# Input activations and latent-key weights fetched in eight joint transfers, opening products of zeros left out, and one copy moved in ScalarE's order, in a decoder layer on eight cores

**Profile.** One profiled execution on the slowest core, in us unless ns is written; L12 is line 12 of the kernel. 1 busy time (PEld: TensorE's weight loads), 2 busy tenths in 40 slices (PEclk: granted clock), 3 DMA queues, 4 the chain that ended last, 5 costly groups with the idle time before them and its releaser, 6 DMA issues.

```text
span 610.2 us, 6614 instructions; the slowest of 8 cores (603.0 to 610.2 us)
## 1 busy us (share of the span) xinstructions
PE 563.6 (92%) x2591; PEld 360.7 (59%) x2591; DVE 517.3 (85%) x473; ACT 409.3 (67%) x342; POOL 0.2 (0%) x4
## 2 busy tenths in 40 slices
PE   7899989999999979999999999989898899889683
PEld 6885665466765545665666666555655455556452
DVE  4697977756768989999998999888897888989987
ACT  4559864744567677687767777767666676666674
POOL 0000000000000000000000000000000000000000
PEclk9999998999999999999999999999899999999998
DMA  8999999999959999999999999999999999999992
GB/s 272 319 340 338 347 328 335 343 343 340 310 174 332 344 342 345 347 313 339 344 347 342 350 318 344 343 346 344 345 320 349 330 350 344 342 330 331 347 322 79
DMA packets 30591, 198.59 MB, mean 325 GB/s; under 512 B 3531, under 2 KB 4572, under 8 KB 7454
## 3 DMA queue, kind: packets, MB, share of 16 engines
q1 hardware_dynamic: 30272, 197.91, 95.9%
q10 hardware_dynamic: 288, 0.26, 0.1%
HBM read 197.64 MB, written 0.52 MB: 325 GB/s over the span
## 4 chain that ended last, share of the span: by engine, by line
DMA 36%; PE 34%; DVE 20%; ACT 5%; SPq 2%; issue 2%; DVEq 0%; ACTq 0%
PE psum L539 26%; DMA raw<-in_w_gate_up 16%; DVE wl L394 15%; DMA raw<-in_w_down 8%; DMA raw_more<-in_w_gate_up 5%; DMA raw<-in_w_mix 5%; ACT wh L389 4%; SPq L481 2%; DMA raw<-in_x_all 2%; PE psum L671 1%; PE psum L647 1%; PE psum L838 1%; DVE y L1392 1%; PE psum L631 1%; PE psum L648 1%
## 5 line engine op out<-in xcount | busy, mean ns | idle before, releaser
L394 DVE TENSOR_TENSOR wl<-raw,wh 128x2048 fp32r<-128x2048 f32 (+4 forms) x184 | 376.0, 2062 | 77.1 <-ACT wh L389 75.8
L389 ACT CAST wh<-raw 128x2048 fp32r<-128x2048 f32 (+4 forms) x184 | 314.7, 1726 | 141.2 <-PE psum L539 54.7
L539 PE MATMUL psum<-wh,x1h 128*66 128x512 f32 x352 | 139.6, 397 | 6.5 <-DVE wl L394 4.8
L539 PE MATMUL psum<-wl,x1h 128*66 128x512 f32 x352 | 138.6, 394 | 0.0
L539 PE MATMUL psum<-wh,x1l 128*66 128x512 f32 x352 | 137.7, 391 | 0.0
L838 PE MATMUL psum<-wh,acts 128*128 128x512 f32 x172 | 71.9, 418 | 9.2 <-DVE wl L394 9.0
L539 PEld LDWEIGHTS psum<-wh,x1h 128*66 128x66 f32 x352 | 48.0, 136 | 46.4 <-issue 8.5
L838 PE MATMUL psum<-wl,acts 128*128 128x512 f32 x172 | 68.9, 401 | 0.0
L539 PEld LDWEIGHTS psum<-wh,x1l 128*66 128x66 f32 x352 | 48.1, 137 | 33.2
L539 PEld LDWEIGHTS psum<-wl,x1h 128*66 128x66 f32 x352 | 48.0, 136 | 29.5
L539 PE MATMUL psum<-wh,xth 128*66 128x512 f32 (+1 forms) x160 | 64.3, 402 | 0.0
(11 more groups left out here) (182 smaller groups left out, 418.9 us busy)
## 6 DMA issues: line engine op xcount, KB each, us to landing
raw<-in_w_gate_up SPq DMA_DIRECT2D x76, 1024.0 KB, 30.0
raw<-in_w_down SPq DMA_DIRECT2D x35, 1024.0 KB, 32.3
raw<-in_w_mix SPq DMA_DIRECT2D x24, 1024.0 KB, 32.2
raw<-in_w_out SPq DMA_DIRECT2D x14, 1024.0 KB, 17.9
raw_more<-in_w_gate_up SPq DMA_DIRECT2D x12, 1024.0 KB, 31.8
raw_more<-in_w_down SPq DMA_DIRECT2D x6, 1024.0 KB, 30.8
raw<-in_w_q SPq DMA_DIRECT2D x4, 1024.0 KB, 24.6
raw<-in_w_uq SPq DMA_DIRECT2D x3, 1024.0 KB, 32.1
```

Source lines behind the costliest of these rows:

```text
L389: nc.scalar.copy(wh[:, s % SPLIT, a:b], raw_of(s)[:, a:b]).then_inc(split_hi, 1)
L394: nc.vector.tensor_tensor(wl[:, s % SPLIT, a:b], raw_of(s)[:, a:b], wh[:, s % SPLIT, a:b].bitcast(F32), ALU.subtract).then_inc(split_lo, 1)
L539: ins = pe.matmul(dst, v(k), w[:, k, :], start=(first and k == 0 and q == 0), stop=(last_ and k == 3 and q == 2))
```

**Old kernel.**

| | us |
|---|---|
| median of 3 executions | 612.52 (612.33 to 612.68) |
| the profiled execution | 612.02 |
| its span, slowest core (core 7) | 610.2 |
| spans of the eight cores | 603.0 to 610.2 |
| PE busy, core 7 | 563.6 (92%) |
| DVE busy, core 7 | 517.3 (85%) |
| ACT busy, core 7 | 409.3 (67%) |
| DMA, mean over the span | 325 GB/s of 198.59 MB |

**Reference program.**

```python
h = x @ w_in                                   # 512 x 2048 times 2048 x 3904
c_q, c_kv, k_r, gate_b, gate_c, x_c = split(h) # 512, 256, 64, 1024, 1024, 1024 columns
q = rms_norm(c_q, q_norm_g) @ w_uq             # 8 heads x (128 + 64)
kv = rms_norm(c_kv, kv_norm_g) @ w_ukv         # 8 heads x (128 + 128)
attn = causal_attention([q_nope, rope(q_rope)], [k_nope, rope(k_r)], v)
conv = gate_b * causal_dwconv(gate_c * x_c, conv_w)
x = layer_norm(ALPHA * x + concat(attn, conv) @ w_out)
g, u = split(causal_dwconv(x @ w_gate_up, ffn_conv_w))
out = layer_norm(ALPHA * x + (silu(g) * u) @ w_down)
```

**Modification.** Three edits, all in the first hundred microseconds.

1. **Joint transfers.** The host lays x and the key weights side by side: stage s holds two blocks of 512 columns of x and 320 of weights, 2 x 832 columns (`KV_UNIT`). Eight stages of 832 KiB take the place of four of 1024 KiB and four of 640 KiB; the bytes are the same. The first two stages come in two pieces each, one block a piece. PE waits for, and releases, one stage where it took a pair. Own columns are copied per stage, 8 copies of 136 columns on ACT and on DVE instead of 4 of 272.
2. **No zeros.** `WARM_FIRST` is 0.
3. **The copies of turned queries** move from j = 6 to j = 5 on ACT, from behind the cast of m9 to ahead of it.

```diff
-EARLY = 4
+EARLY = 2
-X_STAGES = (S_KV, S_KV + 2, S_KV + 4, S_KV + 6)
+KV_UNIT = SEQ + KV_WIDE
-FIRST_CUTS = {0: (0, 1, 2, 4), 1: (0, 1, 2, 4), 2: (0, 2, 4), 3: (0, 2, 4)}
-WARM_FIRST = 16
+FIRST_CUTS = {s: (0, 2, 4) for s in range(EARLY)}
+WARM_FIRST = 0
...
+        def units(v, s):
+            return v[:, s % SPLIT, 0:2 * KV_UNIT].rearrange("p (k n) -> p k n", n=KV_UNIT)
...
@@ split_high (split_low likewise)
-            if s - SPLIT in X_STAGES:
-                nc.scalar.wait_ge(xt_hi, X_STAGES.index(s - SPLIT) + 1)
+            if S_KV <= s - SPLIT < S_Q:
+                nc.scalar.wait_ge(xt_hi, s - SPLIT - S_KV + 1)
...
@@ sync
-            for g in range(EARLY // 2):
-                for n in range(len(pieces(S_KV + 2 * g))):
-                    load_piece(S_KV + 2 * g, n, x_all[g])
-                    load_piece(S_KV + 2 * g + 1, n, w_kv[g])
-            for g in range(EARLY // 2, 4):
-                load(S_KV + 2 * g, x_all[g])
-                load(S_KV + 2 * g + 1, w_kv[g])
-                if g == EARLY // 2:
+            for g in range(8):
+                load(S_KV + g, x_kv[g])
+                if g == 5:
...
@@ tensor
-            for g in range(4):
-                s = S_KV + 2 * g
...
-                last.then_inc(stage_used, 2)
+            for s in range(S_KV, S_Q):
+                high, low = units(wh, s), units(wl, s)
+                for k in range(2):
+                    wait_split(2 * k, s)
...
+                last.then_inc(stage_used, 1)
...
@@ scalar
-            for s in range(S_KV, S_KV + 6):
-                after(s)
-                if s in (S_KV + 1, S_KV + 3):
-                    own_high((s + 3) // 2)
+            for g in range(8):
+                after(S_KV + g)
+                if g + SPLIT < 8:
+                    own_high(g + SPLIT)
...
-                if j == 6:
+                if j == 5:
                     act.wait_ge(q_turned, 1)
                     for n in range(2):
                         act.copy(qnt[:, n * 4 * ROWS:(n + 1) * 4 * ROWS],
...
+def with_weights(xt, w):
+    v = np.concatenate([xt.reshape(4, P, 2, 2, SEQ), w.reshape(4, P, 2, 2, KV_WIDE)], axis=4)
+    return np.ascontiguousarray(v.transpose(0, 2, 1, 3, 4).reshape(8, P, 2 * KV_UNIT))
```

More of the change, by code:

```diff
@@ L351, in length @@
         def length(s):
-            return 4 * KV_WIDE if S_KV <= s < S_Q and (s - S_KV) % 2 == 1 else STAGE
+            return 2 * KV_UNIT if S_KV <= s < S_Q else STAGE
         def pieces(s):
@@ L363, in pieces_to @@
         def pieces_to(s, n=0):
-            first = s // 2 * 2 if s < EARLY else s
-            before = sum(len(pieces(q)) for q in range(first) if q not in UNSPLIT)
-            return before + (2 * n + s % 2 if s < EARLY else n) + 1
+            return sum(len(pieces(q)) for q in range(s) if q not in UNSPLIT) + n + 1
         def landed(s, n):
@@ L866, in own_high @@
             def own_high(g):
-                s = S_KV + 2 * g
+                s = S_KV + g
                 act.wait_ge(split_hi, pieces_to(s, len(pieces(s)) - 1))
[L870 to L876, removed]
-                own_high(g)
-            for s in range(S_KV, S_KV + 6):
-                after(s)
-                if s in (S_KV + 1, S_KV + 3):
-                    own_high((s + 3) // 2)
-            after(S_KV + 6)
-            after(S_KV + 7)
+                act.copy(xth[:, 2 * g:2 * g + 2, :], own_columns(wh, s)).then_inc(xt_hi, 1)
+            for s in range(SPLIT):
+                split_high(s)
+            for g in range(SPLIT):
+                own_high(g)
+            for g in range(8):
+                after(S_KV + g)
+                if g + SPLIT < 8:
+                    own_high(g + SPLIT)
             after(S_Q)
@@ L1100, in _, with after_keys @@
             dve.memset(eps[:, 1:2], RMS_EPS).then_inc(set_up, 1)
[L1103 to L1106, removed]
             def own_low(g):
-                s = S_KV + 2 * g
+                s = S_KV + g
                 dve.wait_ge(split_lo, pieces_to(s, len(pieces(s)) - 1))
-                dve.tensor_copy(xtl[:, 4 * g:4 * g + 4, :], own_columns(wl, s)).then_inc(xt_lo, 1)
-            for g in range(EARLY // 2):
+                dve.tensor_copy(xtl[:, 2 * g:2 * g + 2, :], own_columns(wl, s)).then_inc(xt_lo, 1)
+            def after_keys(g):
+                after(S_KV + g)
+                if g + SPLIT < 8:
+                    own_low(g + SPLIT)
+            for s in range(SPLIT):
+                split_low(s)
+            for g in range(SPLIT):
                 own_low(g)
-            after(S_KV)
-            after(S_KV + 1)
-            own_low(2)
+            after_keys(0)
+            after_keys(1)
             steps = [0]
@@ L1134, in _ @@
             step(dve.tensor_tensor(turns_lo, turns, turns_hi, ALU.subtract))
-            after(S_KV + 2)
-            after(S_KV + 3)
-            own_low(3)
+            after_keys(2)
+            after_keys(3)
             parts = two_pi_parts()
@@ L1141, in _ @@
                 if size == parts[2]:
-                    after(S_KV + 4)
-                    after(S_KV + 5)
+                    after_keys(4)
+                    after_keys(5)
                 for n in counts:
@@ L1149, in _ @@
             assert steps[0] == N_ANGLE, steps
-            after(S_KV + 6)
-            after(S_KV + 7)
+            after_keys(6)
+            after_keys(7)
             for g in range(4):
@@ L1558, in laid_out @@
             "consts": consts, "masks": masks, "positions": pos,
-            "x_all": tiled(x[0][key_order(core)].T, "group"),
+            "x_kv": with_weights(tiled(x[0][key_order(core)].T, "group"), w_kv),
             "x_rows": np.ascontiguousarray(mine[BACK:]), **shared})
     return maps
-ORDER = ["consts", "masks", "vectors", "positions", "x_rows", "x_all", "w_q", "w_kv", "w_uq", "w_uk", "w_uv",
+ORDER = ["consts", "masks", "vectors", "positions", "x_rows", "x_kv", "w_q", "w_uq", "w_uk", "w_uv",
          "w_mix", "w_out", "w_gate_up", "w_down", "kv_gain", "ln2_g", "ln2_b"]
```

27 lines of the change are left out of this document (11 added, 16 removed).

**Outcome.** New time over old: 0.994, so faster.

The changed kernel takes **608.93 us** (median of five executions) against 612.52 us before; the ratio is **0.994, with a 95% interval of 0.9913 to 0.9967**. Four of the five lie between 608.25 and 610.27; in the fifth, 643.68, the cores of one die ran at a lower granted clock, and such executions enter no ratio here. The forecast was 609.1. The profiled execution took 608.45 us, span 606.7, where the sum of the prediction's steps says 608.6. But on core 4, by which that sum goes, two terms were wrong by 1.5 us each and in opposite directions, and core 7, forecast to end at 606.6, ended at 602.1. So the total alone shows little.

A forecast was written before the change was run, and what follows sets the result against it. The first scores' start, held by PE's path and early transfers, was taken to set each core's end. Core 4: 97.4 + 509.4 = 606.8, with 1.8 around the span 608.6, median 0.5 above: 609.1 us; range 606.4 to 612.4.

The forecast's parts named there:

- L647's place sets the end: First score products: moving their start moves that core's end almost one for one, 507.7 to 509.4 us behind.
- the hole: Stretch from 150 to 180 us: 7.2 us without transfers on core 7, which earlier first scores shorten.
- The copies' move: Ahead of the latent queries: the 1.93 us wait goes; core 7 gains 3.4 us, core 4 only 0.6.
- The chains of two paths: Before first scores: m1's landing plus 7.85 us gives turning of cq; m10's plus 7.95 or 8.07 ends DVE's copies.
- The joint transfers: First 10 us: 1.8 us regained on core 4, 0.2 on core 7; at most 3.0 and 1.2.
- The prediction's link: Early loads: everything queued behind, m10 too, lands earlier by the regained transfer time, 1.8 us on core 4.
- The zeros: Start of PE: without them first products lose 1.9 us at the lower clock, covered by 3.6 us regained.
- Core 4's distance to the end: First scores to end on core 4: 509.4 us; growth would mean that another stretch sets the end.
- Transfers no quicker: Rival on the early loads: joint transfers gain nothing, the copies alone give 610.9 us; chance 0.20.
- a cold start that lasts: Rival on the opening products: without zeros the clock stays low for six blocks, 9.6 us, end 616.5; chance 0.07.
- another wait at L631: Rival at the latent queries: they wait for something else, perhaps `w_uk`, not the copies; about 612 us; chance 0.05.
- The clock falling in the new wait ahead of L642: Rival at the first scores: the lower clock follows the new wait, 3.2 us back on core 4, 612.3; chance 0.10.

The follow-up runs named there:

- e8: Changed kernel with the copies of latent queries moved from j = 8 to j = 7 on ACT and DVE: ratio 0.9975 to the kernel before.
- e1: Kernel before with only the copies of turned queries moved to j = 5: ratio 0.9961.
- e2: Changed kernel with the zeros (16) and the copies of turned queries back at j = 6: 620.74 us, one counted execution, no ratio.
- e4: Changed kernel with the copies of turned queries back at j = 6: ratio 0.9955 to the kernel before.
- e5: Kernel before with its first four stages loaded whole, runs of 8192 and 5120 bytes: ratio 0.9958.
- e6: Changed kernel with the first two stages in four pieces each, runs of 1664 bytes: ratio 0.9985 to the kernel before.
- e9: Changed kernel, unaltered, run again on another chip: 613.03 us, ratio 0.9933 to the kernel before.
- e11: Changed kernel with the sixteen opening products of zeros put back, on the chip of e9: 611.96 us, ratio 0.9910 to the kernel before.
- e12: Changed kernel with four stages of the fifth chunk of gate and up weights loaded in half, 2.1 MB less: 610.62 us, ratio 0.9890 to the kernel before.

**Why the prediction was right.**

- **L647's place sets the end** (507.7 to 509.4 us behind it). It fits on this chip, 506.2 to 510.9 in the changed kernel, though no run there moved L647 alone. The distance is no constant: on the other chips it was 508 to 522. There the transfers run at 336 or 339 GB/s from 180 to 560 us instead of 340, and the hole that an earlier L647 closes is used up (e8). The prediction's "as long as there is a hole" was the right limit, and the changed kernel is near it: shares of 0.88 to 0.97 from 150 to 180 us. SP's wait for the heads' outputs, which the prediction gave as the reason for the hole, is 9.2 us on core 7 before and after, while the hole went from 7.2 to 1.2 us: the share shows the hole, the length of that wait does not.
- **The copies' move** is right in each step. The wait ahead of L631 is gone (e1 and the changed kernel, all cores), nothing behind it on ACT moved, and L647 waits for L1270 instead, 0.4 to 1.9 us (forecast 0.5 to 2). What it is worth lies mostly in the clock, which cost core 7 3.2 us: with the copies behind m9's cast (before, e2, e4, e5) 9 of 32 cores fell to the lower clock there, with them ahead of it (changed, e1, e6, e9, e11, e12) 3 of 48.
- **A wait that the prediction did not price** is the one ahead of the turning of cq. PE is now there 1.6 to 2.5 us ahead of ACT's copy on every core, where it waited 0 to 0.8 us before. On cores 2 and 6, which wait longest (2.47 and 2.39), the clock falls behind it, as it did on no core before, and the latent queries start at 87.0 and 86.5 us, on the others at 84.4 to 85.3. Core 2:

```profile
55.15 0.46 PE L583 MATMUL psum<-const,res 66*128 66x66 f32 x4 [2.47 <-ACT res L894]
```

```profile
55.00:60.00 5.00, 4.85 (x17) 0.66 1.00 344
```

  The first scores still wait 0.4 and 0.9 us for the copies there, so it cost them nothing directly. In e9 the clock fell so on four cores, and on core 4 PE reached the first scores 0.8 us behind the copies: the cover is thin.
- **The chains of two paths** hold closely. m1's cast plus 7.85 us gives the turning of cq: 46.56 + 7.85 = 54.41 on core 4. m10's cast plus 8.07 us gives the end of DVE's copies: 87.69 + 8.07 = 95.76 (measured 95.75).
- **The joint transfers were mis-sized** on both cores, by the choice to count the second window's loss only and to take the first as "the start itself". On core 4 the whole 3.0 us came back, 1.2 more than the 1.8 in the sum: its first window rose from 47 to 156 GB/s, and L642 stands at 95.85 where 97.4 was forecast. On core 7, where the sum has 0.2 us and 1.2 at most, no bytes came back by 50 us, yet m10 landed 3.6 us earlier, and L642 stands at 93.94 where 97.3 was forecast. The prediction's link, so many bytes, so much earlier, fails there: some 1.2 MB of later loads no longer move ahead of m10.
- **The zeros**: the forecast was that leaving them out costs nothing. No cost is shown and none is excluded (0.23% between e9 and e11, less than its uncertainty). By the prediction's own sign they were not free on core 3, where the turning of cq comes at 54.11, 0.7 us later than before; but m1 was cast 0.7 us later there too (46.26 for 45.58) and PE waited 2.03 us for ACT, so the opening products are not the cause. The first products run at the lower level and cost 0.12 us more each (0.267 apart, then 0.147), eleven of them on core 4 and some nineteen on core 0, 1.3 to 2.3 us against 1.9. These rows of core 4 show it; the window's clock of 1.00 does not:

```profile
7.39 0.47 PE L565 MATMUL psum<-wl,wh 128*128 128x320 f32 x1
7.66 0.47 PE L565 MATMUL psum<-wh,wl 128*128 128x320 f32 x1
...
9.97 0.31 PE L565 MATMUL psum<-wh,wl 128*128 128x320 f32 x1
10.12 0.31 PE L565 MATMUL psum<-wh 128*128 128x320 f32 x1
```

  The cover was PE's waits for splits, at 16 us (e9, e11) and from 25 to 30 us, where core 4 now is busy for 5.00 of 5 us.
- **Core 4's distance to the end** grew from 509.4 to 510.9, and this second error hid the first. The prediction had named such a growth as a sign of being wrong; that the total fits all the same is luck in part. Core 4's clock fell three times after 470 us (0.66 from 470 to 475 and from 545 to 550; before, 1.00 in both). But core 2, whose mean clock is lower still (0.980 against 0.984), ends 508.5 us behind its first scores, so the cause stays open.
- **Other signs.** The first scores were to start at 96 to 98 us on every core; they start at 93.9 to 96.7, on six of eight before 96. The hole was to be less than 5 us, and it is at most 3.6.
- **The rivals.** Transfers no quicker, a cold start that lasts, another wait at L631: refuted by the windows, by L583 at 54 to 55 us, and by e1. The clock falling in the new wait ahead of L642 is real, only rare: not in the changed kernel's first profile, but on one core of e1, e6 and e9. Core 7 of e9:

```profile
97.94 2.51 PE L642 MATMUL psum<-ct,qat 128*106 128x512 f32 x4 [1.95 <-issue]
```

```profile
100.00:105.00 5.00, 5.00 (x12) 0.50 1.00 331
```

  From there to SP's load after the heads' outputs it is 75.84 us instead of 72.68 (core 5 of e9): 3.2 us, the price that the rival named.

**What to carry to other kernels.**

Where transfers fill the whole span, as here, expect an earlier step on the compute side to pay through the hole in the transfers that it closes; read the DMA share of that hole, core by core, and stop counting where it reaches 1. Judge early transfers by GB/s at a full share, on both cores of a pair: before, the starved cores 2 and 4 ended 5.0 and 5.8 us behind their neighbours 3 and 5 (in the two other pairs the clock of the neighbour fell). Bytes moved are not landings: look at the landing of the stage that is waited for. And a compute wait of one or two microseconds is dear less for its length than for the clock it may take down behind it; a step that comes earlier may open another such wait.

**What the runs showed of the hardware.**

- Two cores of a pair need not share evenly: 47 and 109 GB/s in the first 5 us on cores 4 and 5 before, with runs of 1280 and 2048 bytes of two tensors, 156 and 173 with runs of 3328 bytes of one. Run length alone does not do it: with runs of 1664 bytes of one tensor (e6) no core is starved either (119 to 151 GB/s). The Trainium skill (HBM Reference, "Specifications (TRN2)") says that with both cores of a pair streaming each gets about its share of the memory's bandwidth; from 180 us on the rows agree (340 to 342 GB/s on all eight cores after), in the first 10 us before they do not.
- Loads of 4096 bytes out of rows of 8192 were dearer per byte than whole rows (e12): 6.2 us for 2.1 MB at 342 GB/s, and 3.5 us lost beside, which makes some 217 GB/s for these four (an estimate from the window above). The Trainium skill (DMA: Bandwidth & Descriptors, "Why small descriptors are slow (HBM only)") gives a fixed cost of some three cycles per packet beside 32 bytes a cycle, which would be about 2% at 4096 bytes (an estimate from that page). The measurement says otherwise. Whether it is the shorter run or the half of a row that is left out, no run separates.
- At a share of 1.00, from 180 to 560 us, the changed kernel moves 340 to 342 GB/s on its first chip and 338 to 340 on that of e9; e1 to e8, an edit or two away, move 334 to 337 on two others. For 198.59 MB, 340 against 336 GB/s are 584 against 591 us, 7 of the 9 us by which the kernel before is slower there (an estimate).
- After idle times of 0.85 to 2.53 us ahead of the same products, the latent queries, the clock sometimes fell and sometimes did not; in e4 the longest (2.25 on core 6) left it up, the shortest (0.85 on core 4) did not.
